# Adding each V row two rows later on TensorE, without ScalarE's diagonals made ahead

## The chip, the cores and the metric

The kernel runs on 1 core of one Trainium2 chip. The metric is the device time in microseconds of one execution; the median of three runs counts.

## The reference

One layer of a streaming encoder over 1,024 prompt tokens and 128 sample tokens, float32: a combined projection, two kinds of attention, and then, for each token, 128 single-neuron experts (8 heads x 16 chosen). The part around the change:

```python
u = expert_u[idx]
act = jax.nn.gelu(jnp.einsum('td,thkd->thk', c, u).astype(jnp.float32), approximate=False)
coef = (g * act).astype(c.dtype)
return jnp.einsum('thk,thkd->td', coef, expert_v[idx])
```

After it come a per-layer embedding with a gate, and a last norm.

## The kernel before

The 1,152 tokens are 9 tiles of 128. For each tile there are 128 "rows": row r takes one chosen expert of every token, so that one row is an indirect gather of 128 x 1024 floats of U and, 16 rows later, one of V. GpSimd issues the gathers in order, U into a ring of 4 buffers and V into a ring of 8; VectorE takes each U row's dot products with the tokens; after every 16 rows (a step) ScalarE takes the gelu and VectorE the 16 coefficients. A V row is added either by VectorE (multiply and add) or by TensorE, for which ScalarE first makes a diagonal matrix of the coefficient (a ring of 4), and two matmuls add diagonal times row into `sum_ps`. Every engine's program is one fixed list, in which `go(end)` puts the rows up to `end`; between them stand the next tiles' projection, attention and choice of experts, at fixed row numbers, so that an engine that waits in a row holds up all that stands behind it. GpSimd issues the V gather of row g only when the V row 8 before it was added.

Of the kernel before, what the change touches and what calls it, by code (L numbers as in the profile page):

```python
# [16 lines left out]
T = TP + 1  # L17
# [22 lines left out]
HEADS, TOP, SIDE = 8, 16, 128  # L40
ROWS = HEADS * TOP
# [10 lines left out]
USES = 12  # L52
GROUP_OF = {2: QD, 3: KD, 5: QS, 7: KS, 8: VD, 10: VS}
TURN_OF = {4: QD, 6: KD, 9: QS, 11: KS}
AHEAD = 2
SECOND_HEADS, SECOND_TOKENS, SECOND_CHOSEN, THIRD_PROJECTED = 2, 6, 22, 18
PROJECTED = ROWS + 37
PACE = ((-ROWS, 27), (-64, 48), (THIRD_PROJECTED, 48), (PROJECTED, 2 * USES * T))
# [27 lines left out]
def attend_and_sum_experts(nc, const, ins, qk_turned, new_rows, heads, summed, y):  # L86
# [12 lines left out]
    with ExitStack() as ctx:  # L99
# [363 lines left out]
        def halves_by(r):  # L463


            for (a, first), (z, last) in zip(PACE, PACE[1:]):
                if r < z:
                    done = work_of[first] * (z - a) + (work_of[last] - work_of[first]) * max(r - a, 0)
                    return max(h for h in range(first, last + 1) if work_of[h] * (z - a) <= done)
            return 2 * USES * T  # L470
# [358 lines left out]
        def _(pe):  # L829
# [47 lines left out]
            def project_to(end):  # L877
                for h in range(half_done[0], end):
                    project(h)
                half_done[0] = max(half_done[0], end)  # L880
# [58 lines left out]
            def open_sum(e):  # L939

                pe.wait_ge(h_done, e + 1)
                if e:
                    pe.wait_ge(sum_done, e)
                for n in range(2):
                    mm = nc.tensor.matmul(sum_ps[:, n * W:(n + 1) * W], const.ident, mix[:, n * W:(n + 1) * W],
                                          start=True, stop=False, skip_group_check=True)
                mm.then_inc(opened, 1)

            def add_rows(step, first=0, end=TOP):
                for g in range((step - 1) * TOP + first, (step - 1) * TOP + end):  # L950
                    if step <= 0 or on_vector[g]:
                        continue
                    pe.wait_ge(v_in[g % V_RING], (g // V_RING + 1) * 16)
                    pe.wait_ge(diag_done, by_tensor[g] + 1)
                    for half in range(2):
                        mm = nc.tensor.matmul(sum_ps[:, half * W:(half + 1) * W], diag[:, by_tensor[g] % DIAGS, :],  # L956
                                              v_rows[g % V_RING][:, half * W:(half + 1) * W],
                                              start=False, stop=(g % ROWS == ROWS - 1), skip_group_check=True)
                    mm.then_inc(v_used, 1)
# [2 lines left out]

            def go(end):
                for r in range(row[0], end):
                    if r >= 0:
                        if r % ROWS == TOP and TOP < r < ROWS * T:
                            open_sum(r // ROWS)
                        add_rows(r // TOP, r % TOP, r % TOP + 1)
                    project_to(halves_by(r + 1))
                row[0] = max(row[0], end)  # L970

# [424 lines left out]
            def turn_p(f):  # L1396
                pe.wait_ge(h_in[f % 2], finish_loads(f))
                if f:
                    pe.wait_ge(gated, f)
                else:  # L1400
                    pe.wait_ge(query_done, 4 * TP + 4)
                for k in range(2):
                    mm = nc.tensor.transpose(ple_ps[:, k * P:(k + 1) * P], p_rows[f % 2][:, k, :], const.ident)
                mm.then_inc(p_turned, 1)

            def add_ple(f):
                pe.wait_ge(pT_done, f + 1)
                pe.wait_ge(rest_in, 48)
                for n in range(2):
                    for k in range(2):  # L1410
                        mm = nc.tensor.matmul(ple_ps[:, n * W:(n + 1) * W], pT[:, k, :], w_ple[:, k, n * W:(n + 1) * W],
                                              start=(k == 0), stop=(k == 1))
                mm.then_inc(ple_done, 1)

            def turn_b(f):
                pe.wait_ge(b_done, f + 1)
                if f:
                    pe.wait_ge(gate_taken, 2 * f)
                else:
                    pe.wait_ge(scores_done, 4 * TP + 4)  # L1420
                for n, bank in enumerate((group_ps, out_ps)):
                    for k in range(4):
                        mm = nc.tensor.transpose(bank[:, k * P:(k + 1) * P],
                                                 b_row[:, (4 * n + k) * P:(4 * n + k + 1) * P], const.ident)
                    mm.then_inc(b_turned, 1)
# [9 lines left out]
            for f in range(TP):  # L1435
# [7 lines left out]
                go(ROWS * TP + TOP * f + 12)  # L1443
                sum_gate(f, 1)
                go(ROWS * TP + TOP * f + TOP)
            go(ROWS * T + 8)
            turn_p(TP)
            add_ple(TP)
            go(ROWS * T + TOP)
            turn_b(TP)  # L1450
            for n in range(2):
                sum_gate(TP, n)
# [2 lines left out]
        def _(act):  # L1455
# [50 lines left out]
            def raise_products(step):  # L1506

                act.wait_ge(u_used, step * TOP)
                nc.scalar.activation(gelus[:, (step - 1) % 2, :], dots[:, (step - 1) % 2, :], ACT.Gelu  # L1509
                                     ).then_inc(gelu_done, 1)  # L1510

            def spread(step, first=0, end=TOP):
                if step > 0 and first == 0:
                    act.wait_ge(coef_done, step)
                for g in range((step - 1) * TOP + first, (step - 1) * TOP + end):
                    if step <= 0 or on_vector[g]:
                        continue
                    j = by_tensor[g]
                    if j >= DIAGS:
                        act.wait_ge(v_used, j - DIAGS + 1)  # L1520
                    nc.scalar.mul(diag[:, j % DIAGS, :], const.ident,  # L1521
                                  coef[:, (step - 1) % 2, g % TOP:g % TOP + 1]).then_inc(diag_done, 1)
# [61 lines left out]
            def take_to(end):  # L1584
                for q in range(use_done[0], end):
                    t, j = divmod(q, USES)
                    if j < 2:
                        take_input(t, j)
                    elif j in TURN_OF:
                        take_turn(t, j)  # L1590
                    elif j > 3:
                        take_group(t, j)
                use_done[0] = max(use_done[0], end)
# [3 lines left out]
            def spread_to(end):  # L1597

                for r in range(spread_done[0], end):
                    spread(r // TOP, r % TOP, r % TOP + 1)  # L1600
                spread_done[0] = max(spread_done[0], end)
# [3 lines left out]
            def go(end):  # L1605
                for r in range(row[0], end):
                    if r >= 0:
                        spread_to(min(r + 1 + AHEAD, (r // TOP + 1) * TOP))
                        if r % TOP == TOP - 1 and r < ROWS * T:
                            raise_products(r // TOP + 1)  # L1610
                    take_to(halves_by(r) // 2)
                row[0] = max(row[0], end)
# [387 lines left out]
        def _(dve):  # L2000
# [37 lines left out]
            def rows(step, first=0, end=TOP):  # L2038
                for k in range(first, end if step >= 0 else first):
                    dot(step * TOP + k)  # L2040
                    if step and k and on_vector[(step - 1) * TOP + k - 1]:
                        add_row((step - 1) * TOP + k - 1)

            def weigh(step):

                n = step - 1
                if n >= 0:
                    dve.wait_ge(gates_done, n // 2 + 1 if n < HEADS else choices_made(n // HEADS))
                    dve.wait_ge(gelu_done, step)
                    nc.vector.tensor_tensor(coef[:, n % 2, :], gelus[:, n % 2, :],  # L2050
                                            gate_tile[:, n // HEADS % 2, n % HEADS * TOP:n % HEADS * TOP + TOP],
                                            ALU.mult).then_inc(coef_done, 1)
# [363 lines left out]
            def go(end):  # L2416
                for r in range(row[0], end):
                    if r >= 0:
                        rows(r // TOP, r % TOP, r % TOP + 1)
                        if r % TOP == 0:  # L2420
                            weigh(r // TOP)
                        if r >= ROWS and r % ROWS == TOP + 1:
                            close_sum(r // ROWS - 1)
                    rotate_to(halves_by(r) // 2)
                row[0] = max(row[0], end)
# [408 lines left out]
```

## Time and profile before

| what | value |
|---|---|
| median of 3 runs (lowest to highest) | 3993.82 us (3982.38 to 3994.3) |
| span of the profiled execution | 3988.5 us |
| busy share: TensorE, VectorE, GpSimd, ScalarE | 81%, 72%, 63%, 30% |
| DMA share by stretches of 400 us, the last 388 us | 0.51, 0.96, 0.94, 0.98, 0.98, 0.97, 0.95, 0.95, 0.95, 0.89 |
| chain that ended last, by engine | PE 39%, DMA 15%, POOL 14%, DVE 13%, issue 11%, ACT 7% |

PE is TensorE's matmuls, PEld its weight loads, DVE VectorE, ACT ScalarE, POOL GpSimd, SP SyncE. A busy share is an average over the whole span; the DMA share is the mean busy share of the 16 DMA engines. The waits name what came last before an engine went on.

### The profile page before, as it was taken

How to read it: one execution, taken by the hardware profiler on the slowest of the kernel's cores; microseconds unless marked ns; L12 is line 12 of the kernel's file. 1: busy time of each engine (PE TensorE's matmuls, PEld its weight loads, DVE VectorE, ACT ScalarE, POOL GpSimd, SP SyncE). 2: the span in 40 equal slices, each digit the busy share in tenths (PEclk: the TensorE clock that was granted, in tenths of full speed). 3: DMA queues.
4: the chain of work that ended last, by engine and by line, in shares of the span. 5: the costliest groups of instructions: out<-in, count | busy, mean ns of one | idle time of the engine just before them, and what ended most of it. 6: DMA issues, size and time to landing. Idle time of an engine off the chain costs nothing.

```text
span 3988.5 us, 33505 instructions
## 1 busy us (share of the span) xinstructions
PE 3232.1 (81%) x9308; PEld 1563.7 (39%) x9308; DVE 2872.6 (72%) x5788; ACT 1199.1 (30%) x2325; POOL 2516.2 (63%) x2355
## 2 busy tenths in 40 slices
PE   7776789985978887888889778978788886868877
PEld 3443334442424433443444244434443442323333
DVE  2257988765787687769686877687768687687775
ACT  2441121242125313522452155215431342111211
POOL 0004677655677677677677767675667666567774
PEclk9988999997999999999999999989899998889998
DMA  5247999989999999999999999999999999899996
GB/s 198 90 150 270 338 368 371 380 311 398 359 383 405 370 389 378 380 363 385 364 386 362 386 354 350 358 384 340 323 363 387 365 386 409 311 361 372 390 387 224
DMA packets 456951, 1380.75 MB, mean 346 GB/s; under 512 B 49216, under 2 KB 119744, under 8 KB 455744
## 3 DMA queue, kind: packets, MB, share of 16 engines
q0 software_dynamic: 331776, 1208.11, 78.5%
q1 hardware_dynamic: 98784, 147.78, 10.5%
q10 hardware_dynamic: 26208, 22.72, 1.7%
q8 instruction: 78, 1.28, 0.1%
q14 instruction: 105, 0.86, 0.1%
HBM read 1350.11 MB, written 28.31 MB: 346 GB/s over the span
## 4 chain that ended last, share of the span: by engine, by line
PE 39%; DMA 15%; POOL 14%; DVE 13%; issue 11%; ACT 7%; SPq 1%; ACTq 0%; DVEq 0%; POOLq 0%
PE sum_ps L956 14%; POOL v_ring L768 7%; POOL u_ring L752 7%; DMA u_ring<-expert_u_in,idx_tile 7%; PE z_ps L899 6%; DMA v_ring<-expert_v_in,idx_tile 6%; PE z_ps L851 4%; DVE u_ring L2021 3%; PE z_ps L998 3%; PE sum_ps L851 2%; DVE acc L2035 2%; PE pair_ps L1028 2%; PE pair_ps L1016 2%; DMA qd<-qk_turned 1%; DVE arena L2118 1%
## 5 line engine op out<-in xcount | busy, mean ns | idle before, releaser
L956 PE MATMUL sum_ps<-v_ring,diag 128*128 128x512 f32 x3100 | 1605.6, 653 | 399.9 <-DMA v_ring<-expert_v_in,idx_tile 348.3
L752 POOL DMA_INDIRECT u_ring<-expert_u_in,idx_tile x1152 | 1254.2, 1089 | 792.3 <-DVE dots L2021 476.0
L2021 DVE CUSTOM_DVE_ANT_0 u_ring<-u_ring,z_ps 128x1024 f32<-128x1024 f32 x1072 | 1297.0, 1217 | 401.7 <-DMA u_ring<-expert_u_in,idx_tile 337.0
L768 POOL DMA_INDIRECT v_ring<-expert_v_in,idx_tile x1152 | 1222.2, 1061 | 354.2 <-issue 330.2
L956 PEld LDWEIGHTS sum_ps<-v_ring,diag 128*128 128x128 f32 x3100 | 593.8, 206 | 1163.8 <-DMA v_ring<-expert_v_in,idx_tile 584.9
L2035 DVE SCALAR_TENSOR_TENSOR acc<-v_ring,coef,acc 128x1024 f32<-128x1024 f32 x368 | 472.7, 1284 | 8.6 <-DMA v_ring<-expert_v_in,idx_tile 8.5
L1521 ACT ACTIVATE diag<-ident,coef 128x128 f32<-128x128 f32 x775 | 290.0, 397 | 620.6 <-PE sum_ps L956 565.6
L851 PE MATMUL z_ps<-weights,arena 128*128 128x512 f32 x672 | 308.2, 609 | 18.3 <-ACT arena L1533 10.1
L899 PE MATMUL z_ps<-weights,arena 128*128 128x512 f32 x672 | 298.0, 597 | 1.1 <-ACT arena L1466 1.1
L2286 DVE TENSOR_REDUCE neg_max<-z_ps 128x1 f32<-128x128 f32 (+6 forms) x112 | 89.8, 802 | 192.4 <-PE z_ps L1000 192.1
L1016 PE MATMUL pair_ps<-ident,arena 128*128 128x128 f32 x576 | 109.9, 305 | 112.6 <-ACT arena L1656 90.8
L851 PEld LDWEIGHTS z_ps<-weights,arena 128*128 128x128 f32 x672 | 130.3, 197 | 178.9 <-issue 156.7
L899 PEld LDWEIGHTS z_ps<-weights,arena 128*128 128x128 f32 x672 | 127.6, 192 | 156.7 <-issue 152.8
L1622 ACT ACTIVATE arena<-z_ps,neg_max 128x128 f32<-128x128 f32 (+6 forms) x112 | 87.2, 779 | 336.7 <-DVE neg_max L2286 336.2
L1028 PE MATMUL pair_ps<-arena 128*128 128x64 f32 x1088 | 141.1, 277 | 43.3 <-ACT arena L1643 43.3
L1028 PEld LDWEIGHTS pair_ps<-arena 128*128 128x128 f32 x1088 | 138.3, 195 | 90.6 <-issue 62.9
L739 POOL TENSOR_TENSOR rstat<-rstat,minus_half 128x8 f32<-128x8 f32 (+1 forms) x18 | 20.1, 1116 | 223.2 <-DVE rstat L2070 141.3
L998 PE MATMUL z_ps<-arena,qd 128*128 128x512 f32 (+3 forms) x352 | 140.9, 512 | 23.7 <-DMA qd<-qk_turned 11.7
L1016 PEld LDWEIGHTS pair_ps<-ident,arena 128*128 128x128 f32 x576 | 77.9, 162 | 169.0 <-ACT arena L1656 99.8
L1509 ACT ACTIVATE gelus<-dots 128x16 f32<-128x16 f32 x72 | 15.5, 215 | 409.6 <-DVE dots L2021 409.4
L1643 ACT COPY arena<-pair_ps 128x512 f32<-128x512 f32 (+3 forms) x176 | 84.9, 483 | 153.9 <-PE pair_ps L1016 151.5
L1431 PE MATMUL pair_ps<-weights 128*128 128x512 f32 x288 | 129.0, 603 | 0.7 <-ACT weights L1973 0.7
(261 smaller groups left out, 3319.2 us busy)
## 6 DMA issues: line engine op xcount, KB each, us to landing
u_ring<-expert_u_in,idx_tile POOLq DMA_INDIRECT x1152, 6.8
v_ring<-expert_v_in,idx_tile POOLq DMA_INDIRECT x1152, 6.8
weights<-w_in_in SPq DMA_DIRECT2D x6, 2048.0 KB, 18.2
u_ring<-w_query_in SPq DMA_DIRECT2D x16, 512.0 KB, 4.7
v_ring<-w_query_in SPq DMA_DIRECT2D x16, 512.0 KB, 7.7
weights<-w_out_in SPq DMA_DIRECT2D x2, 4096.0 KB, 24.1
weights<-w_query_in SPq DMA_DIRECT2D x1, 8192.0 KB, 54.3
qk_turned<-arena ACTq DMA_DIRECT2D x28, 256.0 KB, 7.4
```

The lines of the kernel that those rows point to most:

```text
L752: pool.indirect_dma_start(u_rows[r % U_RING][:, :], None, ins["expert_u"], bass.IndirectOffsetOnAxis(ap=idx_tile[:, e % 2, at:at + 1], axis=0)
L768: pool.indirect_dma_start(v_rows[g % V_RING][:, :], None, ins["expert_v"], bass.IndirectOffsetOnAxis(ap=idx_tile[:, e % 2, at:at + 1], axis=0)
L851: mm = nc.tensor.matmul(bank, home.aT[:, k, :], w_in[:, k, g * W:(g + 1) * W], start=(k == 0), stop=(k == KC - 1))
L899: mm = nc.tensor.matmul(acc_ps[:, bank, :], inT[:, k, :], weights[:, k, half * W:(half + 1) * W], start=(k == 0), stop=(k == KC - 1))
L956: mm = nc.tensor.matmul(sum_ps[:, half * W:(half + 1) * W], diag[:, by_tensor[g] % DIAGS, :], v_rows[g % V_RING][:, half * W:(half + 1) * ...
L998: nc.tensor.matmul(z[:, a:a + w], q, kt.rearrange("p j k -> p (j k)")[:, a:a + w], start=True, stop=a + w < width)
L1016: mm = nc.tensor.transpose(group_ps[:, (k - a) * P:(k - a + 1) * P], src[:, k * P:(k + 1) * P], const.ident)
L1028: mm = nc.tensor.matmul(out_ps[:, 64 * h:64 * h + 64], weights_turned(i)[:, k * P:(k + 1) * P], v[:, k, 64 * (h % 2):64 * (h % 2) + 64], s ...
L1431: mm = nc.tensor.matmul(gate_ps[:, n * W:(n + 1) * W], bT[:, k, :], w_gate[:, k, n * W:(n + 1) * W], start=(k == 0), stop=(k == KC - 1))
L1521: nc.scalar.mul(diag[:, j % DIAGS, :], const.ident, coef[:, (step - 1) % 2, g % TOP:g % TOP + 1]).then_inc(diag_done, 1)
L2021: nc.vector.tensor_tensor_reduce(row, row, c, 1.0, 0.0, ALU.mult, ALU.add, dots[:, s % 2, r % TOP:r % TOP + 1]).then_inc(u_used, 1)
L2035: nc.vector.scalar_tensor_tensor(acc[:, :], row, weight, acc[:, :], ALU.mult, ALU.add).then_inc(v_added, 1)
```

## The change

TensorE adds V row `v = r - LAG`, LAG = 2, where it added row `r`; the opening of a tile's sum moves with it, and VectorE closes the sum of the tile before two rows later. ScalarE makes the diagonal of row `r` in row `r`, where it made those up to row `r + 2` (within a step).

```diff
-AHEAD = 2
+LAG = 2
...
             def go(end):
                 for r in range(row[0], end):
-                    if r >= 0:
-                        if r % ROWS == TOP and TOP < r < ROWS * T:
-                            open_sum(r // ROWS)
-                        add_rows(r // TOP, r % TOP, r % TOP + 1)
+                    v = r - LAG
+                    if v >= 0:
+                        if v % ROWS == TOP and TOP < v < ROWS * T:
+                            open_sum(v // ROWS)
+                        add_rows(v // TOP, v % TOP, v % TOP + 1)
                     project_to(halves_by(r + 1))
                 row[0] = max(row[0], end)
...
-            go(ROWS * T + 8)
+            go(ROWS * T + 8 + LAG)
             turn_p(TP)
             add_ple(TP)
-            go(ROWS * T + TOP)
+            go(ROWS * T + TOP + LAG)
...
-                        spread_to(min(r + 1 + AHEAD, (r // TOP + 1) * TOP))
+                        spread_to(r + 1)
...
-                        if r >= ROWS and r % ROWS == TOP + 1:
+                        if r >= ROWS and r % ROWS == TOP + 1 + LAG:
                             close_sum(r // ROWS - 1)
```

## Rows read from the trace of the kernel before

**Rows 1.** Stretches of the span: us, busy us by engine, clock, DMA share, GB/s

```profile
1600.00:2000.00 400.00, 336.23 (x1047) 168.47 (x1045) 310.13 (x611) 148.34 (x277) 289.17 (x275) 0.94 0.98 376
...
2800.00:3200.00 400.00, 339.25 (x1035) 170.17 (x1033) 291.64 (x590) 131.85 (x245) 265.17 (x252) 0.93 0.95 358
```

**Rows 2.** Waits, 500 to 3900 us: waiter, releaser: us, times, longest

```profile
ACT diag L1521 <- PE sum_ps L956: 554.1, 227, 8.2
POOL u_ring L752 <- DVE dots L2021: 399.5, 283, 13.7
...
DVE u_ring L2021 <- DMA u_ring<-expert_u_in,idx_tile: 348.1, 239, 7.2
PE sum_ps L956 <- DMA v_ring<-expert_v_in,idx_tile: 333.7, 220, 12.8
...
DVE neg_max L2286 <- PE z_ps L1000: 165.5, 47, 9.0
...
POOL v_ring L768 <- PE sum_ps L956: 21.8, 71, 0.5
```

## The prediction

> From about 400 us on the kernel is paced by the gathers of expert rows: the DMA engines are 95 to 98% busy in the two stretches shown [rows 1], and the nine stretches from 400 us on leave only about 171 us of DMA time unused (sum of one minus share, times length, over the table). That is the ceiling for any gain of this change; bytes, gathers and arithmetic stay.
>
> The change moves TensorE's two matmuls of each V row behind two more rows of attention, routing and projection work. A V row lands just after the U row gathered beside it, so before, TensorE stops for the landing (333.7 us) and its other work stops with it. ScalarE, in program order too, waits 554.1 us for TensorE to give a diagonal back, and VectorE 165.5 us for attention scores; VectorE's late dots then hold back GpSimd's next U gathers (399.5 us) [rows 2]. With the lag the V row has landed two rows ago, at about 2.9 us a row (400 us for some 138 pairs of gathers, from GpSimd's 275 instructions [rows 1]). Most of the 333.7 us should go, and the scores come earlier. ScalarE's distance to TensorE in rows stays as it was, since its own two rows ahead go too.
>
> Not much of this reaches the end, as VectorE also waits 348.1 us for U rows to land [rows 2], and that is DMA's own pace. I count a fifth of the 165.5 us, or of the 171 us: about 32 us, so 3994 - 32 = 3962 us.
>
> The strongest way to the other side: a V buffer comes free two rows (5.8 us) later, and GpSimd, which waits for it in order, already meets TensorE's release last 71 times (21.8 us, never over 0.5 us [rows 2]); if each such time now costs 1 us of an empty queue, it ends at about 4065 us.
>
> I predict 3962 us, range 3912 to 4012; chances: faster 0.57, within 0.3% 0.2, slower 0.23.

## The result

The changed kernel took 4017.53 us (median of 6 runs, 4007.32 to 4023.7) against 3994.06 us for the kernel before (6 runs, 3978.02 to 3996.76): a ratio of 1.0065, 95% interval 1.0046 to 1.0084. It is slower by about 0.65%. The profiled execution has a span of 4016.4 us, against 3988.5 us; the DMA engines move the same 1380.75 MB, at 344 GB/s in place of 346.

The waits between 500 and 3900 us answer to those of [rows 2] (waiter, what released it, us in total, times, longest; line numbers behind L956 are one higher than before):

```profile
ACT diag L1522 <- PE sum_ps L956: 550.5, 206, 14.5
...
DVE u_ring L2022 <- DMA u_ring<-expert_u_in,idx_tile: 400.5, 278, 6.9
...
POOL u_ring L752 <- DVE dots L2022: 339.2, 262, 8.9
...
PE sum_ps L956 <- DMA v_ring<-expert_v_in,idx_tile: 225.7, 180, 10.6
...
DVE neg_max L2287 <- PE z_ps L1001: 143.2, 50, 8.8
POOL v_ring L768 <- PE sum_ps L956: 136.1, 94, 5.6
```

TensorE waits less for V rows to land (333.7 us became 225.7), and VectorE a little less for scores (165.5 became 143.2). But GpSimd, which waited 21.8 us in all for TensorE to give a V buffer back, never over 0.5 us at a time, now waits 136.1 us, up to 5.6 us at a time; and VectorE waits 400.5 us for U rows in place of 348.1. Part of GpSimd's new wait stands in place of an old one: it waits 339.2 us for VectorE's dots, where it waited 399.5. The two stretches of [rows 1] show the same DMA share or 0.01 less, and fewer bytes a second:

```profile
1600.00:2000.00 400.00, 335.18 (x1032) 165.26 (x1030) 304.93 (x603) 142.42 (x270) 285.38 (x269) 0.95 0.97 371
...
2800.00:3200.00 400.00, 328.18 (x1038) 164.86 (x1036) 305.08 (x594) 140.01 (x245) 272.78 (x254) 0.95 0.95 357
```

Sums over the span don't say where. The starts of GpSimd's U gathers do: every U gather is one row, so the time between two of them is the time of the rows between. The first three lines of the table are means over tiles 1 to 6 in one trace of each kernel, with GpSimd's waits for TensorE in the same rows:

| rows of a tile (GpSimd's) | before, us | after, us | wait for TensorE before, us | after, us |
|---|---|---|---|---|
| 0 to 63 (attention) | 209.3 | 209.8 | 1.4 | 5.2 |
| 64 to 95 (choice of experts: products) | 98.6 | 105.5 | 0.8 | 15.8 |
| 96 to 127 | 88.6 | 89.1 | 0.7 | 0.8 |
| tile 0, all rows | 463.4 | 454.5 | | |
| tile 7, all rows | 446.4 | 440.6 | | |
| tile 8, first to last U gather | 371.7 | 367.1 | | |

The loss stands in rows 64 to 95: 6.9 us a tile, 41 us in six tiles. The other rows of these tiles add about 6 us, and tiles 0, 7 and 8 give 19 us back; together that is the 28 us by which the span grew. GpSimd's wait in rows 64 to 95 grew by more, 15.0 us a tile, but its wait for VectorE's dots in the same rows fell from 9.5 to 5.6 us. The waits over 1.5 us are in the same rows from tile to tile: 77, 88 and 92 in all of tiles 1 to 6, 75 in three, and among the attention rows 24 in five. So one of them can be looked at. First the kernel before in tile 3, GpSimd from 1784 to 1798 us (start, length, what, in brackets the idle time before it and what ended it):

```profile
1784.73 0.95 POOL L752 DMA_INDIRECT u_ring<-expert_u_in,idx_tile  x1 [0.30 <-issue]
1785.99 0.95 POOL L768 DMA_INDIRECT v_ring<-expert_v_in,idx_tile  x1 [0.30 <-issue]
1791.13 0.95 POOL L752 DMA_INDIRECT u_ring<-expert_u_in,idx_tile  x1 [4.20 <-DVE dots L2021]
1792.38 0.95 POOL L768 DMA_INDIRECT v_ring<-expert_v_in,idx_tile  x1 [0.30 <-issue]
1793.63 0.95 POOL L752 DMA_INDIRECT u_ring<-expert_u_in,idx_tile  x1 [0.30 <-issue]
1794.89 0.95 POOL L768 DMA_INDIRECT v_ring<-expert_v_in,idx_tile  x1 [0.30 <-issue]
1796.14 0.95 POOL L752 DMA_INDIRECT u_ring<-expert_u_in,idx_tile  x1 [0.30 <-issue]
```

The same place of the same tile in the changed kernel, GpSimd from 1783 to 1796 us:

```profile
1787.49 0.94 POOL L752 DMA_INDIRECT u_ring<-expert_u_in,idx_tile  x1 [2.73 <-DVE dots L2022]
1793.29 0.95 POOL L768 DMA_INDIRECT v_ring<-expert_v_in,idx_tile  x1 [4.86 <-PE sum_ps L956]
1794.54 1.38 POOL L752 DMA_INDIRECT u_ring<-expert_u_in,idx_tile  x1 [0.30 <-issue]
```

TensorE beside it:

```profile
1784.27 7.03 PE L899 MATMUL z_ps<-weights,arena 128*128 128x512 f32 x16
1791.13 3.60 PE L956 MATMUL sum_ps<-v_ring,diag 128*128 128x512 f32 x8
```

and the dots of VectorE that give the next U gather its buffer:

```profile
1788.30 1.22 DVE L2022 CUSTOM_DVE_ANT_0 u_ring<-u_ring,z_ps 128x1024 f32<-128x1024 f32 x1
1789.45 0.08 DVE L2022 DVE_READ_ACCUMULATOR2_ANT dots<- 128x1 f32 x1
```

TensorE is in a product for the choice of experts: 8 matmuls of the kernel, which the trace shows as 16 (as it shows the two of each V row as four), and 7.03 us without a V row between them. The V gather after the U gather of 1787.49 needs a buffer that TensorE empties only behind that product, so GpSimd stands for 4.86 us. The U gather behind it needs nothing of TensorE, and its buffer was free from about 1789.5 us, but it starts at 1794.54. Before, the same product ran from 1787.91 us:

```profile
1787.91 7.03 PE L899 MATMUL z_ps<-weights,arena 128*128 128x512 f32 x16
```

There GpSimd stopped once for VectorE's dots, and then issued a gather every 1.25 us. Over the rows 80 to 95 of this tile (from one U gather's start to the other's), before and after, the stretches read (us, busy us by engine, clock, DMA share, GB/s):

```profile
1765.34:1812.35 47.01, 45.94 (x128) 21.69 (x127) 31.90 (x95) 8.25 (x20) 32.34 (x32) 1.00 0.95 355
```

```profile
1763.79:1816.08 52.29, 52.29 (x158) 25.88 (x158) 33.62 (x100) 9.92 (x24) 32.39 (x32) 1.00 0.87 311
```

The same 32 gathers take 5.3 us longer, and the DMA engines, the pace of the kernel, fall from 0.95 to 0.87. TensorE has little room here already before the change: it is busy 45.94 of the 47.01 us, and in tiles 3 to 6 its busy share is 0.93 to 0.95 in rows 64 to 95, against 0.76 to 0.78 in rows 96 to 127. So what it falls behind in the products it can make up only after them, and until then the V buffers have to last.

### The profile page after: what moved, and what is told of

It is laid out like the page before. It is cut to its first block, busy times and chain, and to the rows that moved or that the text cites. A ratio compares the mean times of both kernels' runs of the same rounds, so it can differ in the third digit from the quotient of the medians.

```text
span 4016.4 us, 33504 instructions
## 1 busy us (share of the span) xinstructions
PE 3240.3 (81%) x9308; PEld 1558.2 (39%) x9308; DVE 2876.8 (72%) x5788; ACT 1197.2 (30%) x2325; POOL 2526.3 (63%) x2355
## 2 busy tenths in 40 slices
DMA packets 456951, 1380.75 MB, mean 344 GB/s; under 512 B 49216, under 2 KB 119744, under 8 KB 455744
## 4 chain that ended last, share of the span: by engine, by line
PE 35%; DMA 16%; POOL 15%; DVE 14%; issue 12%; ACT 6%; SPq 1%; ACTq 0%; DVEq 0%; POOLq 0%
DMA u_ring<-expert_u_in,idx_tile 12%; PE sum_ps L956 10%; POOL v_ring L768 8%; PE z_ps L899 8%; POOL u_ring L752 7%; PE z_ps L999 3%; DVE u_ring L2022 3%; PE z_ps L851 3%; DVE acc L2036 2%; PE sum_ps L851 2%; PE pair_ps L1029 2%; PE pair_ps L1017 2%; DMA v_ring<-expert_v_in,idx_tile 1%; DMA qd<-qk_turned 1%; DVE arena L2170 1%
## 5 line engine op out<-in xcount | busy, mean ns | idle before, releaser
L956 PE MATMUL sum_ps<-v_ring,diag 128*128 128x512 f32 x3100 | 1562.9, 637 | 259.9 <-DMA v_ring<-expert_v_in,idx_tile 236.4
L956 PEld LDWEIGHTS sum_ps<-v_ring,diag 128*128 128x128 f32 x3100 | 580.8, 202 | 977.8 <-issue 523.8
L851 PE MATMUL z_ps<-weights,arena 128*128 128x512 f32 x672 | 313.3, 617 | 28.2 <-DVE arena L2395 16.5
L899 PE MATMUL z_ps<-weights,arena 128*128 128x512 f32 x672 | 311.3, 618 | 8.8 <-ACT arena L1467 8.8
L739 POOL TENSOR_TENSOR rstat<-rstat,minus_half 128x8 f32<-128x8 f32 (+1 forms) x18 | 20.2, 1124 | 196.8 <-DVE rstat L2071 143.2
```

Of the source, the lines that this page charges most:

```text
L851: mm = nc.tensor.matmul(bank, home.aT[:, k, :], w_in[:, k, g * W:(g + 1) * W], start=(k == 0), stop=(k == KC - 1))
L899: mm = nc.tensor.matmul(acc_ps[:, bank, :], inT[:, k, :], weights[:, k, half * W:(half + 1) * W], start=(k == 0), stop=(k == KC - 1))
```

## The experiments

Theory A: a V buffer comes back two rows later, and behind TensorE's long products GpSimd's gathers, which are issued in order, stop for it. Theory B: the loss comes from ScalarE's later diagonals and from the attention rows. The ratios below are to 13 runs of the kernel before on the same chip (median 3991.84 us).

**No lag where the products are.** In rows 64 to 127 of tiles 1 to 7 TensorE's lag is taken out and ScalarE is two rows ahead again; all else is the change.

```diff
+def lag_of(r):
+    routing = ROWS <= r < ROWS * TP and r % ROWS >= 64
+    return 0 if routing else LAG
...
-                    v = r - LAG
-                    if v >= 0:
+                    for v in range(added[0], r - lag_of(r) + 1):
...
+                        added[0] = v + 1
...
-                        spread_to(r + 1)
+                        spread_to(min(r + 1 + LAG - lag_of(r), (r // TOP + 1) * TOP))
```

> The lag of two rows stays everywhere but in rows 64 to 127 of tiles 1 to 7, where TensorE multiplies for the choice of experts; there TensorE adds V rows without lag and ScalarE makes diagonals two rows ahead again. Theory A (V buffers come back two rows later, and GpSimd's in-order gathers stop behind TensorE's long products at rows 75 to 92): GpSimd's wait for TensorE falls from 136 us to under 60 us, and the kernel is 35 to 45 us below the whole change, 3970 to 3990 us, ratio 0.994 to 0.999 to the kernel before. Theory B (the loss comes from ScalarE's later diagonals and from the attention rows): the time stays within 10 us of the whole change, ratio about 1.006.

Measured: 3985.14 us, ratio 0.9982 (0.9966 to 0.9998). The loss is gone, and a little is won. It is 32 us below the whole change, a little less than the 35 to 45 us expected. Its waits, from 500 to 3900 us:

```profile
POOL u_ring L759 <- DVE dots L2030: 366.5, 275, 8.9
...
POOL v_ring L775 <- PE sum_ps L963: 48.0, 81, 3.8
```

GpSimd's wait for TensorE in rows 64 to 95 is 0.8 us a tile, and these rows take 99.0 us (105.5 with the whole change). Most of the 48.0 us is in rows that kept the lag. This run puts back the orders of two engines there; the last two runs part them.

**The lag only where the products are.** The kernel before, with the same function the other way round (`return LAG if routing else 0`); the tail and the closing of the sum are as before.

> The lag of two rows, with ScalarE not ahead, only in rows 64 to 127 of tiles 1 to 7; everywhere else as before. Theory A: GpSimd waits for TensorE about 13 us a tile at rows 75 to 92 as in the whole change, 75 to 110 us in all, and the kernel is 25 to 45 us slower than before, ratio 1.006 to 1.011. Theory B: at most 10 us slower, ratio under 1.003.

Measured: 4050.75 us, ratio 1.0124 (1.0081 to 1.0167), above the expected range, as is the wait (126.0 us). Waits from 500 to 3900 us:

```profile
POOL v_ring L775 <- PE sum_ps L963: 126.0, 96, 5.6
```

Rows 64 to 95 take 106.4 us a tile, and 17.5 us of them are waits of GpSimd for TensorE. Against 98.6 us before, that is 47 us in six tiles, most of the 69 us by which this trace is longer than that of the kernel before. All four runs (4028.64 to 4059.41 us) are slower than every run of the whole change; tiles 0, 7 and 8 take 469.3, 452.2 and 371.5 us here, and 454.5, 440.6 and 367.1 us with the whole change.

**Six V buffers, no change of order.** The kernel before, whose V gathers go round 6 of the 8 buffers.

```diff
-U_RING, V_RING, DIAGS = 4, 8, 4
+U_RING, V_RING, DIAGS = 4, 6, 4
...
-        v_ring = sb("v_ring", [P, V_RING, D])
+        v_ring = sb("v_ring", [P, 8, D])
...
-        v_rows = [v_ring[:, n, :] for n in range(V_RING)]
+        v_rows = [v_ring[:, n, :] for n in range(8)]
```

> The kernel before, with no lag and ScalarE two rows ahead, but the V gathers go round 6 buffers in place of 8: a gather needs the buffer of two rows later, the same demand on TensorE as the lag makes. Theory A: GpSimd waits for TensorE 100 us or more, in the rows of the products, and the kernel is 20 to 60 us slower than before, ratio 1.005 to 1.015, without any change of order on TensorE or ScalarE. Theory B: within 10 us of before, ratio 0.998 to 1.002.

Measured: 4032.2 us, ratio 1.0103 (1.0073 to 1.0132). Waits from 500 to 3900 us:

```profile
PE sum_ps L956 <- DMA v_ring<-expert_v_in,idx_tile: 352.5, 243, 12.8
POOL u_ring L752 <- DVE dots L2021: 334.1, 273, 8.9
...
POOL v_ring L768 <- PE sum_ps L956: 160.7, 127, 6.2
```

With every engine's order as before, two buffers fewer bring the same wait of GpSimd (160.7 us, 13.8 us a tile of it in rows 64 to 95) and a loss of the same kind. Rows 64 to 95 take 102.3 us a tile, 22 us more than before in six tiles, about half of the 42 us by which this trace is longer; the rest is spread. Whether the loss is larger than that of the change is not clear, as the intervals overlap. TensorE still waits 352.5 us for V rows to land, which the lag lowers.

**TensorE's part alone.** The change, with ScalarE two rows ahead as before.

```diff
+AHEAD = 2
...
-                        spread_to(r + 1)
+                        spread_to(min(r + 1 + AHEAD, (r // TOP + 1) * TOP))
```

> TensorE's lag of two rows alone; ScalarE keeps making its diagonals two rows ahead. Theory A: GpSimd still waits 100 us or more for TensorE and the kernel stays 15 to 45 us slower than before, ratio 1.004 to 1.011. Theory B: the loss goes, ratio 1.002 or less.

Measured: 4048.59 us, ratio 1.0134 (1.0104 to 1.0164), above the expected range. Waits from 500 to 3900 us:

```profile
ACT diag L1523 <- PE sum_ps L957: 745.2, 307, 12.2
...
POOL v_ring L769 <- PE sum_ps L957: 150.7, 97, 5.7
```

So the later diagonals are not the loss: without them the kernel is slower still. A ScalarE that is two rows ahead of a TensorE that lags by two waits 745.2 us for one of the 4 diagonals to come free, where it waits 550.5 us with the whole change. The second half of the change gives back about 0.7% (1.0134 against 1.0065, intervals apart).

Theory B falls: with the lag kept in the attention rows alone the loss is gone, with six buffers and no later diagonal it is there, and without the later diagonals it is larger. What wasn't tried is the lag with ten V buffers, which would give GpSimd its distance back.

## Why the prediction was wrong

It said 3962 us, 3912 to 4012 us; measured were 4017.53 us, and the time moved the other way.

The main cause of the measured outcome is the V buffer that comes back two rows later, in the rows where TensorE multiplies for the choice of experts. (A row is one U gather and one V gather; a tile has 128.) GpSimd's wait for TensorE grew from 21.8 to 136.1 us, and those rows (64 to 95 of a tile) took 105.5 us in place of 98.6, which is 41 us in tiles 1 to 6. With the lag left out in rows 64 to 127 alone the loss went (3985.14 us, ratio 0.9982). With six V buffers in place of eight, and every engine's order as before the change, the wait came to 160.7 us and the kernel again took longer (4032.2 us, ratio 1.0103).

- *From 400 us on the gathers set the pace, and unused DMA time (171 us) is the ceiling of any gain.* This fits: the bytes are the same, and where the change loses time the DMA share falls (0.95 to 0.87 over 16 rows of tile 3). That it could also fall further was not drawn from it.
- *Most of TensorE's 333.7 us of waiting for V rows should go.* It was mis-sized: 225.7 us are left, so 108 us went, a third.
- *The scores come earlier, and a fifth of VectorE's 165.5 us of waiting for them, 32 us, reaches the end.* The waiting fell by 22 us, but in the attention rows (0 to 63) of tiles 1 to 6 nothing arrived: they take 209.8 us a tile, 209.3 us before, and VectorE waits 52 us more for U rows. Only tiles 0, 7 and 8 were faster, by 19 us.
- *GpSimd meets TensorE's release last 71 times, never over 0.5 us; at 1 us each it would end at 4065 us.* This is the step that failed. The mechanism was named, but as the unlikely side, judged by a sum over the whole span, and the sum that gave 3962 us had no term for it. The wait had been small because there was slack. The U ring lets GpSimd run 4 rows ahead of VectorE's dots, and the V ring lets it run 8 rows ahead of TensorE's adding, so TensorE could be about four rows behind VectorE before GpSimd stopped for it. The lag leaves two. In rows 64 to 95 a row took 98.6 / 32 = 3.1 us before, so two rows are 6.2 us by this estimate, and one product takes 7.03 us with no V row in it: four rows cover it, two don't. Both numbers were in the trace before. The 4065 us were too much in turn: GpSimd now waits 94 times, 1.4 us on average, but at the same time its waiting for VectorE's dots fell by 60 us (399.5 us became 339.2).
- *ScalarE's distance to TensorE stays, since its two rows ahead go too.* Held: it waits 550.5 us for TensorE, 554.1 us before. With TensorE's lag alone it waited 745.2 us and the kernel took 4048.59 us.

What a late V buffer costs is more than the V gather. GpSimd issues U and V gathers in one order, so in tile 3 a U gather whose buffer was free from about 1789.5 us started only at 1794.54 us, behind a V gather that had stood 4.86 us. The Trainium skill ("TensorE: Matmul & The Clock Gate", the table of specifications at its head) calls GpSimd's instruction queue a strict FIFO; the trace agrees: no U gather passes a waiting V gather.

What stays open: where no product for the choice of experts stands in the way the lag seems to pay a little. With the lag left out in rows 64 to 127 of tiles 1 to 7 the ratio is 0.9982 (interval 0.9966 to 0.9998), and in the trace this gain stands in tiles 0, 7 and 8 (457.4, 437.5 and 364.0 us, before 463.4, 446.4 and 371.7 us). The other traces agree: in tile 0, in rows 0 to 63 of tile 7 and in tile 8, each of the three kernels that lag there is faster than each of the three that don't (tile 0: 454.5 to 457.4 us with the lag, 463.4 to 469.3 us without). Which wait the lag removes there was not isolated, nor why two thirds of TensorE's waiting for V rows stayed.

## What to carry to other kernels

To consume a buffer later is to have fewer buffers: before a consumer is moved back, count the rows between its release and the refill that needs it, and hold them, in time, against the longest stretch in which that engine does something else. Read this in the stretch where the longest piece stands; a wait that is near zero over the whole span shows only that the slack was enough. Where gathers of two streams are issued by one engine in order, a late buffer of one stops both.

## What was not expected of the hardware

Nothing of the chip itself. Unlooked-for was how little room ScalarE has: with a ring of 4 diagonals, two rows more between it and TensorE's adding raised its wait from 550.5 to 745.2 us and the kernel's ratio from 1.0065 to 1.0134.
